# Branch A of a merged encoder block: the pieces with the last pair of its first two blocks put behind all pieces without it

## The chip, the cores and the metric

The kernel runs on all 8 cores of one Trainium2 chip. Each core computes 128 of the 1024 rows of the output, alone, from its own copy of the context it needs; all cores run the same program on the same weights. The metric is the device time in microseconds of the slowest core.

## The reference

One residual block with two attention branches. Everything is float32.

```
h    = rmsnorm(x, norm_gain)                       # 1024 x 2048
proj = h @ w_in                                    # q, k, v, z of A; q, k, v, z of B; gates g_a, g_b
att_a = chunked_relbias_attention(q_a, k_a, v_a)   # 16 heads of 64, a chunk and 8 before it
u_a  = (silu(z_a) * att_a) @ w_branch_a            # 1024 -> 2048
att_b = sliding_window_sink_gqa(q_b, k_b, v_b)     # 16 heads of 64, 2 key heads
u_b  = (silu(z_b) * att_b) @ w_branch_b
mixed = sigmoid(g_a) * u_a + sigmoid(g_b) * u_b    # 1024 x 2048
y    = rmsnorm(x + mixed @ w_out, final_gain)
```

## The kernel before

The weights come as one long row of pieces of 128 x 1024 floats (512 KB). For every piece SP issues one transfer (L730), ACT copies it to the reduced type as `w_hi` (L673), DVE subtracts to get `w_lo` (L678), and PE multiplies: three products for each pair of operands (L805 high by high, L806 high by low, L807 low by high), so a piece of 2 x 512 columns is six matmuls. There are 10 raw buffers by this time (5 `raw`, 5 `raw_late`) and four split ones (`SPLIT`): the transfer of piece g waits until DVE has split piece g-10, and ACT's copy of piece g waits until PE has used piece g-4. ACT and DVE split three pieces ahead of PE (`LEAD`).

All engines walk through the same steps in the same order. In step g, ACT and DVE first split piece g+3 and then do what the stages of this step ask of them; PE first multiplies piece g and then does its part of the stages. Each engine works strictly in its own order, so a stage that waits holds back the splits behind it:

```
def tick(g, stages):
    ...
    if g + LEAD < PIECES:
        split(g + LEAD)
    for s in stages:
        if s[0] != "own_out":
            run(s)
```

Three parts follow one another at the end.

- The last projection steps, with the attention of the last pair of heads (pair 7) of branch A: `v_turn 7`, `values A 7` and `gated_hi`, `gated_lo A 7` stand in steps 1, 3 and 4 of the next part.
- Branch A, ten pieces (`A_TICKS`), t = 0 to 9 here. Each entry is an output block r of 512 columns and the first of two pairs of heads; block 0 and 1 have only their last two pairs left, (0, 6) and (1, 6), block 2 and 3 have all eight. A piece with pairs 6 and 7 needs `head_lo` of pair 7 (L1442). When a block has its last piece, `u_out r` on DVE multiplies it by its gate (L1471) and adds branch B (L1477). `mix_turn r` transposes the mixed block: four transposes on PE (L1027), a copy `mix_hi` on ACT (L1229), a subtraction `mix_lo` on DVE (L1297).
- The output projection, 32 pieces (`OUT_PIECES`), called out 0, out 1 and so on here. The first eight need the transposed block 0 alone; block 1 is needed from out 8 on. Ahead of out 0, PE waits for both `u_out 0` and `u_out 1`, and for `mix_lo` of block 0:

```
pe.wait_ge(u_taken, 2)
...
if t < OUT_EARLY or r == 0:

    pe.wait_ge(turn_taken, TURN["mix_turn", kt0 * P // HALF] + 1)
```

Every transposition shares one bank, so `mix_turn 1` on PE also waits until `mix_lo` of block 0 has been read out.

Of the kernel before, what the change touches and what calls it, by code (L numbers as in the profile page):

```python
# [140 lines left out]
assert len(AT) == len(STEPS) == 2 * len(TILES) + OWN_PIECES * (len(GROUPS) - 1) + 4 * BR_PIECES + EARLY_BLOCKS * EARLY_PIECES  # L141


A_TICKS = [(2, 0), (2, 2), (2, 4), (3, 0), (3, 2), (0, 6), (1, 6), (3, 4), (2, 6), (3, 6)]
A_DONE = [A_TICKS.index((r, BKT - OWN_KT)) for r in range(OUT_BLOCKS)]
BRANCH_TICKS = len(A_TICKS)
AT_OUT = AT_BRANCH + BRANCH_TICKS
# [44 lines left out]
def stage_table():  # L192
# [3 lines left out]
    def put(step, pos, *stages):  # L196

        if len(step) == 2:
# [125 lines left out]
    put(("kv", 11, 1), 3, ("a_turn", 7, 1), ("own_out", 15))  # L324

    branch = {1: [("v_turn", 7)], 3: [("values", A, 7)], 4: [("gated_hi", A, 7), ("gated_lo", A, 7)],
              5: [("u_out", 0)], 6: [("u_out", 1)], 7: [("mix_turn", 0)], 9: [("mix_turn", 1)]}
    out = {4: [("u_out", 2)], 9: [("u_out", 3)], 12: [("mix_turn", 2)], 15: [("mix_turn", 3)]}
    for r, done in enumerate(OUT_DONE):
        if r == OUT_PARTS - 1:  # L330
            out.setdefault(done, []).append(("y_base",))
# [3 lines left out]


HEAD_STAGES, STAGES, BRANCH_STAGES, OUT_STAGES = stage_table()


# [94 lines left out]
def build(nc, ext_rows, x_t, x_own, gain, final_gain, weights, table_a, table_b, sinks, sel_a, sel_b, far_mask, near_mask,  # L434
          ident_in, out):

    with ExitStack() as ctx:
# [363 lines left out]
        def _(pe):  # L801
# [260 lines left out]

            for t, (r, kt0) in enumerate(A_TICKS):
                g = AT_BRANCH + t
# [501 lines left out]
def weight_pieces(w_in, w_branch_a, w_branch_b, w_out):  # L1566
# [18 lines left out]
    def block_piece(w, r, kt0):  # L1585
        part = w.reshape(-1, P, w.shape[-1])[kt0:kt0 + OWN_KT, :, r * HALF:(r + 1) * HALF]
        return part.transpose(1, 0, 2).reshape(1, P, COLS)
# [14 lines left out]
    for what, n, o in STEPS:  # L1602
# [5 lines left out]
        else:  # L1608
            pieces.append(block_piece(w_branch_b if what == "bb" else w_branch_a, n, OWN_KT * o))
    for r, kt0 in A_TICKS:  # L1610
        pieces.append(block_piece(w_branch_a, r, kt0))
# [43 lines left out]
```

## Time and profile before

| | |
|---|---|
| median of three timed runs | 613.4 us (595.79, 613.40, 613.69) |
| span of the profiled execution, core 0 (slowest) | 594.8 us |
| the timed run nearest to it | 595.79 us, 1.0 us more than its span |
| spans of the eight cores | 586.4 to 594.8 us |
| PE busy on core 0 | 578.4 us, 97% |
| DVE busy, ACT busy | 436.4 us (73%), 374.3 us (63%) |
| moved by DMA | 133.91 MB, mean 225 GB/s |

The profile holds one execution. Its times count from the first instruction of the core; the time of the whole execution is not on the page, and the nearest timed run is set beside the span for it. "Busy" is a share of the whole span, so it says little about the last 70 us, which have limits of their own.

### The profile page before, as it was taken

To read this page: it belongs to the slowest core of one execution; us is meant where nothing else is said; L and a number is where in the kernel's file an instruction comes from. 1 tells how busy PE (TensorE), PEld (TensorE's weight loads), DVE (VectorE), ACT (ScalarE), POOL (GpSimd) and SP (SyncE) were. 2 spreads that over 40 slices of the span, in tenths; PEclk is the share of its full clock that TensorE was granted. 3 is DMA by queue.
4 is the path that set the end of the run, shared out by engine and by line. 5 is a ranking of instruction groups with operands and counts; after the bars stand their busy time and mean duration, and the time that the engine had idled before them with its cause. 6 is when DMAs were issued, how large, how long until landed. Compare 5 with 4: busy or idle time off the path is not lost.

```text
span 594.8 us, 8322 instructions; the slowest of 8 cores (586.4 to 594.8 us)
## 1 busy us (share of the span) xinstructions
PE 578.4 (97%) x3176; PEld 503.3 (85%) x3176; DVE 436.4 (73%) x561; ACT 374.3 (63%) x476; POOL 66.2 (11%) x55
## 2 busy tenths in 40 slices
PE   7999999999999999999999999999999999999994
PEld 6887889988888889888898888988889888878864
DVE  3988557866868776786866786766687577599985
ACT  5855435766568566656675777556656556677775
POOL 0654400000301000003002201000000000000012
PEclk8999999999999999999999999999999999999998
DMA  8995347568557565757597657868886976899991
GB/s 223 323 318 197 106 161 190 185 222 264 177 147 220 201 198 185 243 143 207 179 222 162 220 166 251 286 198 266 237 264 208 303 248 223 256 336 341 320 336 74
DMA packets 42535, 133.91 MB, mean 225 GB/s; under 512 B 5184, under 2 KB 9728, under 8 KB 42368
## 3 DMA queue, kind: packets, MB, share of 16 engines
q1 hardware_dynamic: 38176, 129.19, 68.2%
q10 hardware_dynamic: 4320, 4.20, 4.5%
q8 instruction: 25, 0.41, 0.3%
q14 instruction: 14, 0.11, 0.1%
HBM read 132.27 MB, written 1.10 MB: 224 GB/s over the span
## 4 chain that ended last, share of the span: by engine, by line
PE 81%; DMA 8%; DVE 5%; ACT 3%; issue 1%; SPq 0%; DVEq 0%; ACTq 0%
PE ps L866 28%; PE ps L805 15%; PE ps L807 15%; PE ps L806 15%; DMA raw<-weights_in 8%; PE ps L915 4%; DVE w_lo L678 3%; ACT w_hi L673 1%; PE ps L975 1%; DMA raw_late<-weights_in 1%; PE ps L982 1%; PE ps L935 1%; DVE k_cross L1388 0%; PE ps L948 0%; DVE sig L1471 0%
## 5 line engine op out<-in xcount | busy, mean ns | idle before, releaser
L678 DVE TENSOR_TENSOR w_lo<-raw,w_hi 128x1024 fp32r<-128x1024 f32 (+1 forms) x205 | 257.0, 1267 | 81.9 <-ACT w_hi L673 79.0
L673 ACT ACTIVATE w_hi<-raw 128x1024 fp32r<-128x1024 f32 (+1 forms) x205 | 213.5, 1055 | 119.1 <-PE ps L807 54.1
L805 PE MATMUL ps<-w_hi,x_hi 128*128 128x512 f32 x336 | 134.3, 400 | 3.3 <-DVE w_lo L665 3.3
L806 PE MATMUL ps<-w_lo,x_hi 128*128 128x512 f32 x336 | 131.9, 392 | 0.0
L807 PE MATMUL ps<-w_hi,x_lo 128*128 128x512 f32 x336 | 131.8, 392 | 0.0
L866 PE MATMUL ps<-x_hi,w_hi 128*128 128x320 f32 x384 | 88.2, 311 | 1.1 <-DVE w_lo L678 1.0
L866 PE MATMUL ps<-x_hi,w_lo 128*128 128x320 f32 x384 | 87.5, 309 | 0.0
L866 PE MATMUL ps<-x_lo,w_hi 128*128 128x320 f32 x384 | 87.4, 309 | 0.0
L805 PEld LDWEIGHTS ps<-w_hi,x_hi 128*128 128x128 f32 x336 | 63.5, 189 | 16.6 <-DVE w_lo L665 3.4
L807 PEld LDWEIGHTS ps<-w_hi,x_lo 128*128 128x128 f32 x336 | 63.4, 189 | 13.9
L806 PEld LDWEIGHTS ps<-w_lo,x_hi 128*128 128x128 f32 x336 | 63.6, 189 | 11.4 <-issue 0.2
L866 PEld LDWEIGHTS ps<-x_hi,w_hi 128*128 128x128 f32 x384 | 64.5, 188 | 3.2 <-DVE w_lo L678 1.8
L866 PEld LDWEIGHTS ps<-x_hi,w_lo 128*128 128x128 f32 x384 | 64.2, 188 | 0.0
L866 PEld LDWEIGHTS ps<-x_lo,w_hi 128*128 128x128 f32 x384 | 64.2, 188 | 0.0
L1556 POOL TENSOR_TENSOR bias_a<-bias_a,near_sb 128x256 f32<-128x256 f32 x16 | 13.2, 847 | 231.7 <-DMA bias_a<-ext_rows 231.7
L678 DVE TENSOR_TENSOR w_lo<-raw_late,w_hi 128x1024 fp32r<-128x1024 f32 x23 | 28.6, 1261 | 4.7 <-ACT w_hi L673 4.7
L1544 POOL TENSOR_TENSOR square_sum<-square_sum,square 128x640 f32<-128x640 f32 x14 | 28.6, 2041 | 22.8 <-ACT square L1128 22.4
L673 ACT ACTIVATE w_hi<-raw_late 128x1024 fp32r<-128x1024 f32 x23 | 24.1, 1058 | 10.6 <-DMA raw_late<-weights_in 7.4
L805 PE MATMUL ps<-w_hi,mix_hi 128*128 128x512 f32 (+1 forms) x80 | 28.9, 361 | 1.2 <-DVE w_lo L678 0.9
L1551 POOL TENSOR_TENSOR bias_b<-bias_b,near_sb 128x256 f32<-128x256 f32 x16 | 16.9, 1076 | 117.2 <-DMA bias_b<-ext_rows 117.2
L807 PE MATMUL ps<-w_hi,mix_lo 128*128 128x512 f32 (+1 forms) x80 | 27.9, 348 | 0.0
L806 PE MATMUL ps<-w_lo,mix_hi 128*128 128x512 f32 (+1 forms) x80 | 27.8, 348 | 0.0
(153 smaller groups left out, 719.5 us busy)
## 6 DMA issues: line engine op xcount, KB each, us to landing
raw<-weights_in SPq DMA_DIRECT2D x204, 512.0 KB, 5.9
raw_late<-weights_in SPq DMA_DIRECT2D x23, 512.0 KB, 11.2
x_land<-x_t_in SPq DMA_DIRECT2D x16, 320.0 KB, 8.9
bias_a<-ext_rows ACTq DMA_DIRECT2D x14, 128.0 KB, 5.4
bias_b<-ext_rows ACTq DMA_DIRECT2D x14, 128.0 KB, 5.6
residual<-x_own_in SPq DMA_DIRECT2D x1, 1024.0 KB, 11.3
raw<-weights_in SPq DMA_DIRECT2D x2, 256.0 KB, 6.9
z_t<-final_gain_in SPq DMA_DIRECT2D x2, 256.0 KB, 7.0
```

What stands on the lines that cost most here:

```text
L673: nc.scalar.activation(w_hi[:, g % SPLIT, part], raw_piece(g)[:, part], ACT.Copy).then_inc(hi_ready, 1)
L678: nc.vector.tensor_tensor(w_lo[:, g % SPLIT, part], raw_piece(g)[:, part], w_hi[:, g % SPLIT, part].bitcast(F32), ALU.subtract).then_inc(l ...
L805: nc.tensor.matmul(out_ap, s_hi, m_hi, start=first, stop=False, skip_group_check=shared)
L806: nc.tensor.matmul(out_ap, s_hi, m_lo, start=False, stop=False, skip_group_check=shared)
L807: return nc.tensor.matmul(out_ap, s_lo, m_hi, start=False, stop=last, skip_group_check=shared)
L866: mm = nc.tensor.matmul(ps[:, KV_BANK + h, :HALF_CTX], w[:, g % SPLIT, cols], x[:, kt, h * HALF_CTX:(h + 1) * HALF_CTX], start=(kt == 0 an ...
L915: mm = nc.tensor.matmul(ps[:, bank_of(h), :width], q, k[:, cols], start=(n == 0), stop=(n == 1))
L935: mm = nc.tensor.transpose(T[:, u * P:(u + 1) * P], tok[:, u * P:(u + 1) * P], ident[:, :])
L975: mm = nc.tensor.transpose(T[:, j * P:(j + 1) * P], probs[:, j * P:(j + 1) * P], ident[:, :])
L1544: nc.gpsimd.tensor_tensor(square_sum[:, (kt + 1) % 2], before, square[:, kt % 2], ALU.add)\
L1551: last = nc.gpsimd.tensor_tensor(bias_b[:, a], bias_b[:, a], near_sb[:, B], ALU.add)
L1556: last = nc.gpsimd.tensor_tensor(bias_a[:, a, FAR:], bias_a[:, a, FAR:], near_sb[:, A], ALU.add)
```

## The change

In `A_TICKS`, the piece (3, 4) moves from place 7 to place 5, ahead of (0, 6) and (1, 6), which move to places 6 and 7. Thus two pieces instead of one lie on PE between `values A 7` and the first piece that needs pair 7. `u_out 0` and `u_out 1` go from steps 5 and 6 to steps 6 and 7, `mix_turn 0` from step 7 to step 8, and `mix_turn 1` from step 9 of this part to the step of out 1. The order of the pieces in memory follows `A_TICKS`; their number, size and buffers stay.

```
-A_TICKS = [(2, 0), (2, 2), (2, 4), (3, 0), (3, 2), (0, 6), (1, 6), (3, 4), (2, 6), (3, 6)]
+A_TICKS = [(2, 0), (2, 2), (2, 4), (3, 0), (3, 2), (3, 4), (0, 6), (1, 6), (2, 6), (3, 6)]
...
     branch = {1: [("v_turn", 7)], 3: [("values", A, 7)], 4: [("gated_hi", A, 7), ("gated_lo", A, 7)],
-              5: [("u_out", 0)], 6: [("u_out", 1)], 7: [("mix_turn", 0)], 9: [("mix_turn", 1)]}
-    out = {4: [("u_out", 2)], 9: [("u_out", 3)], 12: [("mix_turn", 2)], 15: [("mix_turn", 3)]}
+              6: [("u_out", 0)], 7: [("u_out", 1)], 8: [("mix_turn", 0)]}
+    out = {1: [("mix_turn", 1)], 4: [("u_out", 2)], 9: [("u_out", 3)], 12: [("mix_turn", 2)], 15: [("mix_turn", 3)]}
```

## Rows read from the trace of the kernel before

**Rows 1.** Spans and granted TensorE clock of two of the eight cores.

```profile
core 0: 594.8 us, clock 0.994
...
core 3: 586.4 us, clock 0.996
```

**Rows 2.** Windows of core 0, busy us by engine, granted clock, DMA share, GB/s.

```profile
510.00:520.00 10.00, 9.03 (x56) 8.08 (x55) 5.88 (x8) 6.04 (x8) 0.00 (x0) 1.00 0.99 295
...
560.00:570.00 10.00, 10.00 (x54) 8.24 (x53) 8.14 (x8) 6.85 (x8) 0.00 (x0) 1.00 0.97 307
570.00:580.00 10.00, 9.13 (x36) 5.91 (x35) 8.91 (x9) 7.63 (x11) 1.84 (x2) 1.00 0.92 338
```

**Rows 3.** Timeline of PE on core 0: start us, us, instruction, [idle before].

```profile
529.91 0.39 PE L807 MATMUL ps<-w_hi,head_lo 128*128 128x512 f32 x1
531.21 0.47 PE L805 MATMUL ps<-w_hi,head_hi 128*128 128x512 f32 x1 [0.92 <-DVE head_lo L1442]
...
532.67 0.40 PE L805 MATMUL ps<-w_hi,head_hi 128*128 128x512 f32 x1
...
534.05 0.39 PE L805 MATMUL ps<-w_hi,head_hi 128*128 128x512 f32 x1
...
535.42 0.60 PE L1027 MATMUL ps<-ident,sig 128*128 128x128 f32 x4
...
538.63 0.60 PE L1027 MATMUL ps<-ident,sig 128*128 128x128 f32 x4
538.99 0.47 PE L805 MATMUL ps<-w_hi,mix_hi 128*128 128x512 f32 x1
```

**Rows 4.** Timeline of DVE on core 0, same columns.

```profile
530.78 0.28 DVE L1442 TENSOR_TENSOR head_lo<-z_t,head_hi 128x128 fp32r<-128x128 f32 x1
531.48 1.23 DVE L678 TENSOR_TENSOR w_lo<-raw,w_hi 128x1024 fp32r<-128x1024 f32 x1 [0.41 <-ACT w_hi L673]
532.88 0.69 DVE L1471 TENSOR_TENSOR sig<-ps,sig 128x512 f32<-128x512 f32 x1 [0.17 <-PE ps L807]
533.60 0.69 DVE L1477 TENSOR_TENSOR sig<-sig 128x512 f32<-128x512 f32 x1
534.21 1.22 DVE L678 TENSOR_TENSOR w_lo<-raw_late,w_hi 128x1024 fp32r<-128x1024 f32 x1
535.35 0.68 DVE L1471 TENSOR_TENSOR sig<-ps,sig 128x512 f32<-128x512 f32 x1
...
536.68 1.22 DVE L678 TENSOR_TENSOR w_lo<-raw_late,w_hi 128x1024 fp32r<-128x1024 f32 x1
537.81 0.68 DVE L1297 TENSOR_TENSOR mix_lo<-ps,mix_hi 128x512 fp32r<-128x512 f32 x1
538.41 2.35 DVE L678 TENSOR_TENSOR w_lo<-raw_late,w_hi 128x1024 fp32r<-128x1024 f32 x2
...
541.28 1.21 DVE L678 TENSOR_TENSOR w_lo<-raw_late,w_hi 128x1024 fp32r<-128x1024 f32 x1
```

**Rows 5.** Timeline of ACT on core 0, same columns.

```profile
532.93 1.06 ACT L673 ACTIVATE w_hi<-raw_late 128x1024 fp32r<-128x1024 f32 x1 [1.48 <-PE ps L807]
...
536.06 0.60 ACT L1229 ACTIVATE mix_hi<-ps 128x512 fp32r<-128x512 f32 x1 [0.68 <-PE ps L1027]
```

**Rows 6.** Waits on core 0, 520 to 595 us: total us, times, longest.

```profile
ACT w_hi L673 <- DMA raw<-weights_in: 4.4, 8, 1.4
...
ACT w_hi L673 <- DMA raw_late<-weights_in: 3.7, 6, 1.2
```

**Rows 7.** DMA issues of core 0 in 534 to 542, then 542 to 550 us: median us to landing.

```profile
raw_late<-weights_in SPq DMA_DIRECT2D x4, 512.0 KB, 8.0
...
raw<-weights_in SPq DMA_DIRECT2D x5, 512.0 KB, 12.0
```

**Rows 8.** Windows of core 2, then of core 3, columns as in Rows 2.

```profile
572.00:576.00 4.00, 3.40 (x15) 2.37 (x14) 3.36 (x3) 2.63 (x3) 1.66 (x1) 1.00 0.99 390
...
572.00:576.00 4.00, 3.85 (x28) 3.49 (x27) 3.69 (x4) 2.71 (x3) 1.47 (x1) 1.00 0.24 93
```

## The prediction

> **What bounds the kernel now.** I read the spans of the cores first, since the slowest alone sets the time. Core 0 needs 594.8 us, core 3 only 586.4, at the same clock [rows 1]: two cores with the same work differ by 8.4 us, so something other than the work bounds the slow one. The windows of core 0 say what: from 510 to 570 us its DMA engines are full (a share of 0.99 in the first of the six windows of 10 us, 0.97 in the last, 0.92 in the one behind them) while they move some 300 to 340 GB/s [rows 2]. In that stretch PE, DVE and ACT work at the pace at which pieces land. The waits agree: between 520 and 595 us ACT stands 4.4 + 3.7 = 8.1 us, in 8 + 6 waits, before a piece that has not landed [rows 6]. So on core 0 the end is set by a transfer queue that never runs empty: the last piece lands when all bytes are through, whatever PE did in between.
>
> The change edits a place before that, at 529 to 542 us. There I read the timelines of PE, DVE and ACT side by side [rows 3, 4, 5]. PE issues six matmuls in 534.05 - 532.67 = 1.38 us, 0.23 each, so piece t = 4 is issued by 529.91 + 0.23 = 530.14. The next piece, (0, 6), begins at 531.21, released by `head_lo`: a gap of 1.07 us, which the view counts as 0.92 of idle time [rows 3]. This is the wait that the change aims at. The second thing to see is DVE in the same stretch: from 531.48 on it has only 0.17 us of idle time up to the end of the rows; each split takes it 537.81 - 536.68 = 1.13 us, a `u_out` 534.21 - 532.88 = 1.33, a `mix_lo` 538.41 - 537.81 = 0.60 when more work follows at once [rows 4]. DVE is full. And third, `mix_lo` of block 0 ends at 537.81 + 0.68 = 538.49, and PE's `mix_turn 1`, which waits for it, starts at 538.63, 0.14 later: PE has no reserve there [rows 3, 4].
>
> **The change, part by part.**
>
> *The stall goes.* Behind t = 4 PE takes (3, 4). Its pairs 4 and 5 are long done, and its split, three steps ahead of it, lies before `head_lo` in DVE's order. So it runs 530.14 to 531.51 without a gap. `head_lo` is issued at 530.78 and released PE at about 531.2 [rows 3, 4], 0.3 us before (0, 6) wants it. (0, 6) runs 531.51 to 532.88, (1, 6) to 534.26, (2, 6) to 535.63. Before, t = 6 started at 532.67; now at 531.51: 1.16 us are won on PE (the gap of 1.07, and 0.09 by which the first matmul behind a gap is longer). From below the gain could be 0.9, the counted idle time; I take 1.16.
>
> *DVE does not follow.* The split of piece 8 stays at 531.48 to about 532.7, since its copy waits for t = 4. The copy of piece 9 waits for t = 5; before it started at 532.93 for a t = 5 that ended at 532.67, 0.26 later [rows 3, 5], now at 531.77, done 532.83. DVE's own order is now one split further before each `u_out`: split 9 from 532.86 to 533.99; `u_out 0` to 535.32 (532.88 + 1.33 = 534.21 before); split 10 to 536.45; `u_out 1` to 537.78; split 11 to 538.91; then `mix_lo` of block 0, 538.91 to 539.59. Before it ended at 538.49: it is 1.10 us later, one split, since the stall on PE had cost DVE only the 0.17 us [rows 4].
>
> *The cover of the turn goes.* `mix_turn 0` on PE comes behind t = 8 at 535.63, with `u_out 0` done at 535.32, so it does not wait; it takes 0.35. t = 9 then runs to about 537.45. Before, two pieces (2.76 us) lay between `mix_turn 0` and the wait for `mix_lo`, now one. ACT's copy is no problem: it started 0.64 us behind the turn before [rows 3, 5], so it ends at about 536.9; it is DVE's queue that makes `mix_lo` late. PE waits from 537.45 to 539.59 + 0.14 = 539.73: a new gap of 2.28 us in place of the one of 1.07.
>
> *`mix_turn 1` moves.* It stood between t = 9 and out 0 and took 538.99 - 538.63 = 0.36 us [rows 3]. Now it stands behind out 1, where `u_out 1` is long done, and out 8 is the first to want it, six pieces or 8 us later; its copy (0.60) and `mix_lo` (0.60) lie under PE's pieces. It costs the same 0.36 on PE, merely later. Behind it on ACT is queued the copy of piece 15 (for out 5), and on DVE its split; by the same replay that split ends at about 546.0, and PE reaches out 5 at 547.1. It hides; without this cover it would cost the missing part of 1.1 us.
>
> *Sum on PE of core 0.* Out 0 starts at 539.73 instead of 538.99 (+0.74), with `mix_turn 1` still to do (+0.36): +1.10 us. Bounds: if ACT, DVE and PE interleave more kindly, -1.16; if both `u_out` and the turn each wait once more behind a split (1.13), +2.2.
>
> *SP's queue.* A transfer is issued when DVE has split the piece ten before. Splits 9 and 10 come 1.35 and 1.36 us earlier than before (534.21 to 532.86, 536.68 to 535.32), split 11 comes 0.63 earlier (538.41 to 537.78), split 12 equal, and those of out 4 to 7 about 1.2 later. Does the queue run empty? Transfers issued between 534 and 542 us land a median of 8.0 us after issue, those between 542 and 550 us 12.0 us [rows 7]. At 0.524 MB and 338 GB/s [rows 2] a piece takes 1.55 us, so five to eight pieces are under way. A delay of 1.2 us takes less than one of them: no DMA time is lost. With the same bytes and no empty moment the last landing stays. The 1.10 us then come out of ACT's 8.1 us of waits for landings [rows 6] and cost nothing. SP has nothing moved, and POOL's work lies elsewhere.
>
> *The faster cores.* Core 3 is 8.4 us ahead; the 1.1 us may be fully on its path and make it 587.5. That is still 7.3 us below core 0.
>
> **A rule of the skill weighed.** In the last microseconds bandwidth is shared: while core 3 had almost stopped loading (a share of 0.24 and 93 GB/s from 572 to 576 us), core 2 beside it moved 390 GB/s [rows 8] against 338 or less in the full windows of core 0 [rows 2]. The Trainium skill, HBM Reference, Specifications, says that the two cores of a pair share the bandwidth of their domain and that a core streaming alone gets well above the share; these rows agree. It speaks against this change, if slightly: by it a neighbour that loads for longer takes rate from core 0 (rival 4, +0.2 us), by a fixed rate nothing changes.
>
> **Sum.** 594.8 + 0.0 = 594.8 for the span, with 1.0 around it 595.8, the lowest run. The other two timed runs are 3% above it, and their median of 613.4 is what I apply the difference to: 613.4. What differs 2% or less can't be told from no change by the measurement of this kernel.
>
> **The rivals.**
> 1. *The queue holds (forecast).* +0.0, from -0.3 to +0.3. For it: the DMA share of 0.97 to 0.99 and ACT's 8.1 us. Against: the share of 0.92 from 570 to 580 us, in which the last pieces land. 613.4. Chance 0.60.
> 2. *PE's delay reaches the end, slower.* `mix_lo` waits behind one more split, and the 1.10 us are handed through to the last piece. This decides if the waits for landings of the slowest core are below 1.1 us in all, or if a core bound by PE is the slowest; 8.1 us speak against it. 614.5, with the upper bound 615.6. Chance 0.18.
> 3. *The removed stall reaches the end, faster.* This needs DVE to do `mix_lo` early enough, and DVE-paced issues that bring landings forward: -1.16, so 612.2. DVE's lack of idle time and the full queue both speak against it. Chance 0.10.
> 4. *Shared bandwidth.* Cores that end early end their loads 1.1 us later, and the late neighbour has the higher rate for so much less time: (390 - 338) / 338 x 1.1 = +0.2 us, so 613.6. Chance 0.07.
> 5. *The change does something else:* the order of pieces brings another wait, of a size that I don't see. Chance 0.05, of which 0.02 faster by over 2% and 0.03 slower.
>
> **Range and chances.** Cases 1 to 4 lie within 1.2 us below and 2.2 above nothing, all within 2%: 0.95. The timed runs before run from 595.79 to 613.69, and either end may be the median of three; the range is therefore 595.79 - 1.2 = 594.6 to 613.69 + 1.5 = 615.2.
>
> **What the profile after would show.** Right: no gap on PE before (0, 6), and `head_lo` done first; a gap of about 2.3 us before out 0, released by `mix_lo`; `mix_lo` of block 0 behind the split of piece 11; `mix_turn 1` behind out 1 with nobody waiting for it; the DMA share of the slowest core still near 1 from 510 to 570 us; ACT's waits for landings there about 1 us less. Wrong: ACT no longer waiting for landings on the slowest core and PE late by 1 us to the end (case 2); PE early in the output part and landings earlier (case 3); a time 2% or more off, with the clock or the DMA rate of a stretch changed.

## The result and the profile after

In six timed runs each, the changed kernel took a median of 615.39 us (613.47 to 617.59), the kernel before 613.52 us (595.79 to 615.42). The ratio on record is 1.0318, interval [1.0249, 1.0388], but it can't be read as the price of the change: in most runs of either kernel some pairs of cores are granted a lower TensorE clock for some 160 us early on (0.81 from about 17 to 176 us on core 4 of the profile below) and end about 18 us later than the others, no run of the changed kernel happened to be free of it, and one of before was (595.79). Two later comparisons, with 14 runs of the changed kernel beside 23 of before and with 13 beside 30, gave 1.0026 [1.0007, 1.0045] and 1.0015 [0.9986, 1.0044]. By these the change costs 0.9 to 1.5 us of 596; the second interval alone also allows no change at all. I also compare the spans of single cores at full clock, which each run lists; their differences are given with a 95% interval that takes the cores as independent, so it is rather too narrow. "The later core" is the one of a pair of neighbours (0 and 1, 2 and 3, and so on) that ends later in its run; the time of the kernel is set by one of these.

The profiled execution of the changed kernel has these spans. Core 4 is one of the cores with the lower clock; core 7 is read below, since it is at full clock and ends within 0.2 us of core 0 of before [rows 1].

```profile
core 0: 590.3 us, clock 0.994
...
core 4: 611.7 us, clock 0.944
...
core 7: 595.0 us, clock 0.991
```

The timeline of PE on core 7 (start us, us, instruction, idle before it) answers to [rows 3]. The first row is the last matmul of t = 4, the second the first of t = 5, now (3, 4): nothing lies between, where before there was the gap of 0.92. The gap is now before out 0, and it is 2.19.

```profile
529.64 0.39 PE L807 MATMUL ps<-w_hi,head_lo 128*128 128x512 f32 x1
529.87 0.39 PE L805 MATMUL ps<-w_hi,head_hi 128*128 128x512 f32 x1
...
535.40 0.63 PE L1027 MATMUL ps<-ident,sig 128*128 128x128 f32 x4
...
537.02 0.40 PE L807 MATMUL ps<-w_hi,head_lo 128*128 128x512 f32 x1
539.61 0.58 PE L805 MATMUL ps<-w_hi,mix_hi 128*128 128x512 f32 x1 [2.19 <-DVE mix_lo L1297]
...
540.41 0.63 PE L807 MATMUL ps<-w_hi,mix_lo 128*128 128x512 f32 x1
540.84 0.63 PE L805 MATMUL ps<-w_hi,mix_hi 128*128 128x512 f32 x1
...
543.33 0.40 PE L805 MATMUL ps<-w_hi,mix_hi 128*128 128x512 f32 x1
...
544.02 0.60 PE L1027 MATMUL ps<-ident,sig 128*128 128x128 f32 x4
```

The rows behind 539.61 show something that before has nowhere: the matmuls of out 0 are 0.43 us apart (540.41 to 540.84) instead of 0.23, and their own time is 0.63 instead of 0.39. The windows of core 7 and then of core 1 (busy us of PE, weight loads, DVE, ACT, GpSimd, then granted clock, DMA share, GB/s) name it: behind the gap core 7 is granted half its clock, the 1.2 GHz level, and makes 6 matmuls in 2 us; core 1, with the same gap, stays at the full one.

```profile
540.00:542.00 2.00, 2.00 (x6) 1.61 (x5) 1.73 (x2) 0.00 (x0) 0.00 (x0) 0.50 0.91 330
```

```profile
540.00:542.00 2.00, 2.00 (x9) 1.65 (x10) 2.00 (x2) 0.39 (x1) 0.00 (x0) 1.00 0.99 313
```

DVE on core 7 answers to [rows 4]. It has `head_lo` done at 530.79, 0.4 us before (0, 6) begins at about 531.23. Then both `u_out` stand behind one more split each, and `mix_lo` of block 0 begins at 538.77, directly behind the split of piece 11.

```profile
530.51 0.28 DVE L1442 TENSOR_TENSOR head_lo<-z_t,head_hi 128x128 fp32r<-128x128 f32 x1
...
533.84 0.69 DVE L1471 TENSOR_TENSOR sig<-ps,sig 128x512 f32<-128x512 f32 x1
...
536.31 0.69 DVE L1471 TENSOR_TENSOR sig<-ps,sig 128x512 f32<-128x512 f32 x1
537.03 0.69 DVE L1477 TENSOR_TENSOR sig<-sig 128x512 f32<-128x512 f32 x1
537.64 1.22 DVE L678 TENSOR_TENSOR w_lo<-raw_late,w_hi 128x1024 fp32r<-128x1024 f32 x1
538.77 0.68 DVE L1297 TENSOR_TENSOR mix_lo<-ps,mix_hi 128x512 fp32r<-128x512 f32 x1
```

In the output part of core 7, PE stands once for a piece, 0.4 us near the end. The waits from 520 to 596 us (total us, times, longest) show no wait of ACT for a landing, where [rows 6] had 8.1 us of them. The DMA share is 0.96 to 1.02 in the windows of 10 us from 510 to 570 us, as the prediction said.

```profile
ACT w_hi L673 <- PE ps L807: 10.7, 23, 3.8
ACT mix_hi L1229 <- PE ps L1027: 3.4, 4, 1.2
...
PE ps L805 <- DVE mix_lo L1297: 2.2, 1, 2.2
...
PE ps L805 <- DVE w_lo L678: 0.4, 1, 0.4
```

### The profile page after: what moved, and what is told of

Its sections match the earlier page's. It is cut to its first block, busy times and chain, and to the rows that moved or that the text cites. A ratio compares the mean times of both kernels' runs of the same rounds, so it can differ in the third digit from the quotient of the medians.

```text
span 611.7 us, 8322 instructions; the slowest of 8 cores (588.9 to 611.7 us)
## 1 busy us (share of the span) xinstructions
PE 597.8 (98%) x3176; PEld 522.2 (85%) x3176; DVE 435.5 (71%) x561; ACT 374.4 (61%) x476; POOL 66.2 (11%) x55
## 4 chain that ended last, share of the span: by engine, by line
PE 90%; DMA 3%; DVE 3%; ACT 2%; issue 1%; SPq 0%; DVEq 0%; ACTq 0%
PE ps L866 28%; PE ps L805 18%; PE ps L807 18%; PE ps L806 18%; PE ps L915 4%; DVE w_lo L678 2%; DMA x_land<-x_t_in 1%; PE ps L975 1%; ACT w_hi L673 1%; DMA raw<-weights_in 1%; DMA raw_late<-weights_in 1%; PE ps L982 1%; PE ps L935 1%; PE ps L948 0%; PE ps L1016 0%
## 5 line engine op out<-in xcount | busy, mean ns | idle before, releaser
L805 PE MATMUL ps<-w_hi,x_hi 128*128 128x512 f32 x336 | 139.1, 414 | 1.5 <-DVE w_lo L665 1.2
L806 PE MATMUL ps<-w_lo,x_hi 128*128 128x512 f32 x336 | 136.6, 407 | 0.0
L807 PE MATMUL ps<-w_hi,x_lo 128*128 128x512 f32 x336 | 136.5, 406 | 0.0
L866 PE MATMUL ps<-x_hi,w_hi 128*128 128x320 f32 x384 | 89.9, 316 | 0.4 <-DVE w_lo L678 0.3
L805 PEld LDWEIGHTS ps<-w_hi,x_hi 128*128 128x128 f32 x336 | 66.9, 199 | 15.8 <-issue 2.1
L807 PEld LDWEIGHTS ps<-w_hi,x_lo 128*128 128x128 f32 x336 | 66.9, 199 | 14.3
L806 PEld LDWEIGHTS ps<-w_lo,x_hi 128*128 128x128 f32 x336 | 67.0, 199 | 11.8 <-issue 0.3
L866 PEld LDWEIGHTS ps<-x_hi,w_hi 128*128 128x128 f32 x384 | 66.3, 194 | 2.6 <-DVE w_lo L678 1.1
L866 PEld LDWEIGHTS ps<-x_lo,w_hi 128*128 128x128 f32 x384 | 65.9, 194 | 0.0
L866 PEld LDWEIGHTS ps<-x_hi,w_lo 128*128 128x128 f32 x384 | 65.9, 194 | 0.0
L805 PE MATMUL ps<-w_hi,mix_hi 128*128 128x512 f32 (+1 forms) x80 | 28.8, 360 | 2.6 <-DVE mix_lo L1297 2.2
```

Of the source, the lines that this page charges most:

```text
L805: nc.tensor.matmul(out_ap, s_hi, m_hi, start=first, stop=False, skip_group_check=shared)
L806: nc.tensor.matmul(out_ap, s_hi, m_lo, start=False, stop=False, skip_group_check=shared)
L807: return nc.tensor.matmul(out_ap, s_lo, m_hi, start=False, stop=last, skip_group_check=shared)
L866: mm = nc.tensor.matmul(ps[:, KV_BANK + h, :HALF_CTX], w[:, g % SPLIT, cols], x[:, kt, h * HALF_CTX:(h + 1) * HALF_CTX], start=(kt == 0 an ...
```

## The experiments

The theories by the letters that the expectations use. P: the delay of PE goes through to the end. Q: the full transfer queue holds the end and swallows it. S or O: the new order of the pieces costs by itself. V: DVE's own full row of work sets the stretch from 530 to 550 us. G: the removed stall is a gain. H: PE's work is the bound, and only the time in which PE really stood for a landing is slack.

### The changed kernel again

Edit: none, twice.

> The changed kernel itself, timed again beside the kernel before. Theory P (the delay passes through PE): the cores that set the time run late by some 18 us, their weights have landed, and they are bound by PE in the output part. The new gap of 2.2 us before out 0 in place of one of 0.9, and mix_turn 1 after it, cost them 1.1 us, and where the matmuls behind the gap run at the 1.2 GHz level another 1.7 us; the median comes out 1.1 to 2.8 us above before, a ratio of 1.002 to 1.005. Theory Q (transfers hold the end, the difference seen is only a difference of which runs were drawn): 0.0, ratio 1.000, once both kernels have drawn as many undisturbed runs. Theory S (the new order itself makes more cores lag): ratio near 1.03 again, with no run of the changed kernel near 596.

> The changed kernel a third time, on whatever chip this is, to see whether the 1.0 to 1.4 us that undisturbed cores lose repeat. Theory V: spans of undisturbed cores 1.0 to 1.4 us above the kernel before, ratio of times 1.001 to 1.003. Rival: the first was this chip's chance, 0.0.

Measured: ratio 1.0026 [1.0007, 1.0045] and 1.0015 [0.9986, 1.0044]. Cores at full clock span 592.3 us against 590.9 (+1.4 ± 0.6), and 591.9 against 590.7 (+1.2 ± 0.6). The changed kernel has runs at 595.8 and 596.2 us, so theory S falls. The loss repeats and lies where P put it. The two comparisons taken together, the earlier core of each pair loses 1.8 ± 0.4 us and the later one 0.9 ± 0.3. Of the 24 cores in the three profiles of the changed kernel, 12 have the stretch at 1.2 GHz behind the gap. In none of the eleven profiles of other kernels here does any core; their longest gap on PE in this part is 1.30 us.

What this stretch costs can be read inside one profile. I call the time from the first matmul of out 0 to the last high-by-high one (L805) the output part. First core 0 of the changed kernel, which has the low clock, then core 2, which has not:

```profile
534.70 0.47 PE L805 MATMUL ps<-w_hi,mix_hi 128*128 128x512 f32 x1 [2.20 <-DVE mix_lo L1297]
...
582.32 0.28 PE L805 MATMUL ps<-w_hi,mix_hi 128*128 128x256 f32 x1
```

```profile
534.88 0.47 PE L805 MATMUL ps<-w_hi,mix_hi 128*128 128x512 f32 x1 [2.20 <-DVE mix_lo L1297]
...
580.93 0.28 PE L805 MATMUL ps<-w_hi,mix_hi 128*128 128x256 f32 x1
```

That is 47.62 us against 46.05. Over the cores of the three profiles that have the full clock early on, the nine with the stretch take 47.55 to 47.65 us, the eleven without it 45.73 to 47.09, on average 46.24: about 1.4 us of the low clock arrive at the end of the output part.

### A delay of PE by itself, 4.5 and 2.3 us

```
+            for _ in range(20):                     # 10 in the second
+                nc.tensor.matmul(ps[:, KV_BANK + 1, :], head_hi[:, A, 0], head_hi[:, A, 0:4]..., start=True, stop=True)
             pe.wait_ge(u_taken, 2)
```

> The kernel before with twenty such matmuls between t = 9 and out 0, 20 x 0.227 = 4.5 us of PE work with no gap and no other change: it measures how much of a delay of PE at this place reaches the end. Theory P: all of it on the cores that set the time, +4.5 us (ratio 1.007). Theory Q: ACT's 8.1 us of waits for landings swallow it, +0.0 to +0.5 us.

> The kernel before with ten unread matmuls ahead of out 0, 10 x 0.227 = 2.27 us of PE work; twenty of them (4.54 us) cost undisturbed cores 3.9 us. Theory H (PE's own queue of work is the bound and the transfers give only the gaps in which PE stood): a core's slack is the time by which its output part is longer than 45.3 us, 0 to 2.8 us, 1.2 us on average; the ten cost 1.4 to 2.0 us on average, most on the earlier core of a pair. Theory Q (ACT's 8 us of waits for landings are slack): 0.0 to 0.3 us.

Measured on cores at full clock: twenty cost 594.9 - 590.9 = 3.95 ± 0.75 us of 4.54, ten cost 591.9 - 590.7 = 1.26 ± 0.54 us of 2.27 (time: 1.0011 [0.9986, 1.0036]). The earlier core of each pair of neighbours loses 1.93 ± 0.46 us by the ten, the later 0.59 ± 0.45; by the twenty they lose 4.49 and 3.41. So the first 2.3 us pass to a half, and the next 2.3 as a whole, within the noise: the slack is some 1 us on the mean core, 1.1 to 1.7 on the later one of a pair and 0.1 to 0.3 on the earlier, not 8. The output part says the same: the eight cores of before take 45.28 to 48.10 us for it, 46.57 on average and core 0 48.01; the four cores at full clock with the twenty matmuls all take 45.5. Core 2 of the run with twenty shows where the waits for landings went. First its PE timeline, then its waits from 530 to 597 us.

```profile
538.33 4.81 PE L1085 MATMUL ps<-head_hi 128*128 128x512 f32 x20
542.98 0.39 PE L805 MATMUL ps<-w_hi,mix_hi 128*128 128x512 f32 x1
...
588.46 0.28 PE L805 MATMUL ps<-w_hi,mix_hi 128*128 128x256 f32 x1
```

```profile
ACT w_hi L673 <- PE ps L807: 12.6, 23, 4.4
```

ACT now waits 12.6 us for PE to free a buffer and no longer for a landing, so ACT's waits did take up the delay, as I had said. The landings did not move either. The DMA issues of the last two weights of core 2 (count, size, median us to landing), in the kernel before and with the twenty: issued at about 566.5 and 567.8 us before, and at 570.5 and 571.7 with the twenty, 4 us later. They land at about 579.3 and 580.6 before, at 579.5 and 580.7 with the twenty.

```profile
raw_late<-weights_in SPq DMA_DIRECT2D x2, 512.0 KB, 12.8
```

```profile
raw_late<-weights_in SPq DMA_DIRECT2D x2, 512.0 KB, 9.0
```

But the core ends at 596.4, where core 2 of before ended at 593.4. The output part of core 2 of before:

```profile
538.27 0.48 PE L805 MATMUL ps<-w_hi,mix_hi 128*128 128x512 f32 x1
...
585.50 0.28 PE L805 MATMUL ps<-w_hi,mix_hi 128*128 128x256 f32 x1
```

It begins 542.98 - 538.27 = 4.71 us later with the twenty and takes 45.48 us instead of 47.23. So 1.75 us of the 4.71 are taken up and 2.96 are left, and the core ends 3.0 us later. PE had not been waiting for most of the time in which ACT waited.

### The gap filled

The same ten matmuls in the changed kernel, where they lie in the gap of 2.2 us. Out 0 begins no later for them: from the last matmul of t = 4 to out 0 it is 9.96 to 9.97 us on every core, with the ten and without.

> The changed kernel with ten matmuls that nobody reads (head_hi by head_hi, 128 x 512, into a bank that out 0 overwrites) between t = 9 and the waits before out 0: 10 x 0.227 = 2.3 us of PE work in the gap of 2.2 us. They cost at most 0.2 us by themselves. Theory P: the matmuls behind the gap stay at 0.227 us on every core, the 1.7 us of the low clock go away on the cores that had it, and 1.1 us against before stay: median 0.5 to 1.5 us below the changed kernel. Theory Q: the same time as the changed kernel. Theory S: the same as the changed kernel.

> The changed kernel with ten unread matmuls in the gap before out 0, a second time, for a closer value of what the low clock behind the gap costs. Undisturbed cores 0.7 us below the changed kernel as in the first, that is 1.6 us times the share of cores (5 in 8) that showed it; rival: no difference, the first was chance.

```profile
533.75 2.45 PE L1085 MATMUL ps<-head_hi 128*128 128x512 f32 x10
536.10 0.47 PE L805 MATMUL ps<-w_hi,mix_hi 128*128 128x512 f32 x1
...
536.88 0.40 PE L805 MATMUL ps<-w_hi,mix_hi 128*128 128x512 f32 x1
```

The fill ends as out 0 begins, and the matmuls of out 0 are at 0.23 again, on all 16 cores of the two profiles. Cores at full clock are 0.7 ± 0.8 and 0.3 ± 0.6 us above before (time of the second: 1.001 [0.9987, 1.0033]), where the changed kernel was 1.4 and 1.2 above. The difference of 0.7 to 0.9 us is what half of the cores at 1.4 to 1.6 us each would give; one such difference alone would not be clear of noise. The two comparisons taken together, the earlier core of a pair loses 0.9 ± 0.5 us against before and the later one -0.1 ± 0.4, where in the changed kernel the later one lost 0.9 ± 0.3. So on the later cores the delay of PE by itself costs nothing that is seen, and their loss comes with the low clock.

### The later mixing undone, the new order kept

```
-              6: [("u_out", 0)], 7: [("u_out", 1)], 8: [("mix_turn", 0)]}
+              6: [("u_out", 0)], 7: [("u_out", 1), ("mix_turn", 0)]}
```

> The changed kernel with mix_turn 0 back in step 7 (behind u_out 1), all else as changed: the later mixing is undone, the new order of the pieces stays. Theory V (DVE sets this stretch; PE only has room for the stall): PE stands about 1 us ahead of mix_turn 0 for u_out 0, out 0 starts with no gap of 2.2 us and no matmuls at the low clock; spans of undisturbed cores as in the kernel before, within 0.3 us, and 1.0 to 1.5 us below the changed kernel. Theory O (the order of the pieces costs by itself): as slow as the changed kernel. Theory G (the removed stall is a gain of its own): 1.0 us below the kernel before.

Measured: 1.0001 [0.9974, 1.0027]; cores at full clock 590.7 against 590.7 (0.0 ± 0.6). On PE of core 4 the win of 1.2 us turns into a wait for `u_out 0` ahead of `mix_turn 0`, and out 0 starts without one:

```profile
536.55 0.63 PE L1027 MATMUL ps<-ident,sig 128*128 128x128 f32 x4 [1.29 <-DVE sig L1477]
...
539.77 0.39 PE L805 MATMUL ps<-w_hi,mix_hi 128*128 128x512 f32 x1
```

So the order of the pieces by itself neither costs (O) nor gains (G) the 1 us that these theories asked for. From the last matmul of t = 4 to out 0 it is 8.97 to 9.00 us on all eight cores, where before had 9.03 to 9.08: DVE comes to the same point at almost the same time (V).

### One part alone: mix_turn 1 behind out 1

```
-              5: [("u_out", 0)], 6: [("u_out", 1)], 7: [("mix_turn", 0)], 9: [("mix_turn", 1)]}
-    out = {4: [("u_out", 2)], ...
+              5: [("u_out", 0)], 6: [("u_out", 1)], 7: [("mix_turn", 0)]}
+    out = {1: [("mix_turn", 1)], 4: [("u_out", 2)], ...
```

> The kernel before with one part of the change alone: mix_turn 1 behind out 1. Theory V: DVE does the same work in the same stretch, PE's four transposes are done 2.8 us later, 0.0 within 0.3 us against before. Theory O: 0.0 as well. If the later mix_turn 1 were the cost, some +1 us.

Measured: cores at full clock 591.0 against 590.7 (+0.3 ± 0.9); no ratio of times is on record. Nothing is seen, but 1 us could hide here.

### DVE's order mended, then relieved

`late_mix_fixed` starts from the changed kernel:

```
-              6: [("u_out", 0)], 7: [("u_out", 1)], 8: [("mix_turn", 0)]}
+              6: [("u_out", 0)], 8: [("mix_turn", 0), ("u_out", 1)]}
...
-            pe.wait_ge(u_taken, 2)
...
-                if kt0 == 0 and Y_BANKS[r] == U_BANKS[2]:
-                    pe.wait_ge(u_taken, 3)
+                if kt0 == 0 and Y_BANKS[r] in U_BANKS[:3]:
+                    pe.wait_ge(u_taken, U_BANKS.index(Y_BANKS[r]) + 1)
...
+                for s in stages:                       # on DVE, ahead of split(g + LEAD)
+                    if s == ("mix_turn", 0):
+                        run(s)
```

> The changed kernel, with DVE's mix_lo of block 0 ahead of its split of piece 11, u_out 1 behind mix_turn 0, and the wait for u_out 1 only where its bank is written again (out 6). By my replay out 0 starts at about 537.7 instead of 539.7, so the gap before it is 0.2 us, and with mix_turn 1 behind out 1 PE is 1.0 us ahead of the kernel before. Theory P: 1.0 us below before (ratio 0.998) and 2 to 4 us below the changed kernel, no matmuls at the low clock. Theory Q: the same time as both. Theory S: as slow as the changed kernel, since the order of the pieces is the same.

Measured: 1.0005 [0.9982, 1.0028]; cores at full clock 591.3 against 590.9 (+0.3 ± 0.7). The gap before out 0 is gone (`mix_lo` in the first row below is behind only two splits and one `u_out` of this stretch), and out 0 begins 7.9 us behind the last matmul of t = 4, 1.16 earlier than before, yet the 1.0 us ahead of before did not come. DVE of core 1:

```profile
532.23 0.69 DVE L1296 TENSOR_TENSOR mix_lo<-ps,mix_hi 128x512 fp32r<-128x512 f32 x1 [0.30 <-ACT mix_hi L1228]
532.83 1.22 DVE L678 TENSOR_TENSOR w_lo<-raw_late,w_hi 128x1024 fp32r<-128x1024 f32 x1
533.97 0.69 DVE L1470 TENSOR_TENSOR sig<-ps,sig 128x512 f32<-128x512 f32 x1
...
537.57 1.22 DVE L678 TENSOR_TENSOR w_lo<-raw,w_hi 128x1024 fp32r<-128x1024 f32 x1
538.70 0.68 DVE L1296 TENSOR_TENSOR mix_lo<-ps,mix_hi 128x512 fp32r<-128x512 f32 x1
539.30 3.49 DVE L678 TENSOR_TENSOR w_lo<-raw,w_hi 128x1024 fp32r<-128x1024 f32 x3
```

From 532.23 on every row begins where the one ahead of it ends: DVE is full, and what PE starts earlier it loses while it waits for the splits behind: from out 0 to the last high-by-high matmul core 1 takes 580.03 - 533.07 = 46.96 us, core 2 of the changed kernel 580.93 - 534.88 = 46.05.

```profile
533.07 0.47 PE L805 MATMUL ps<-w_hi,mix_hi 128*128 128x512 f32 x1
...
580.03 0.28 PE L805 MATMUL ps<-w_hi,mix_hi 128*128 128x256 f32 x1
```

`fixed_pool` takes three of DVE's sums away and gives them to GpSimd:

```
+                    if r:                            # u_out r on DVE, ahead of its sum
+                        return
...
+            for r in range(1, OUT_BLOCKS):           # on GpSimd
+                pool.wait_ge(u_taken, r + 1)
...
+                nc.gpsimd.tensor_tensor(sig[:, A, r], sig[:, A, r], sig[:, B, r], ALU.add).then_inc(mixed_ready, 1)
```

> late_mix_fixed with the sums of u_out 1, 2 and 3 (L1477, 0.61 us of DVE each) done by GpSimd: DVE has 1.8 us less to do in its full stretch. Theory V: the 0.9 us that late_mix_fixed gives back behind out 1, waiting for splits, go away, so that undisturbed cores end 0.7 to 1.0 us below the kernel before; late landings may take part of it on the later core of a pair. Rival: GpSimd's sums slow DVE or PE waits for them, no gain over late_mix_fixed.

Measured: 1.0011 [0.9991, 1.0031]; +0.1 ± 0.6 us. The rival held, in both of its halves. Timelines of DVE, of GpSimd and of PE on core 0:

```profile
534.08 3.42 DVE L679 TENSOR_TENSOR w_lo<-raw_late,w_hi 128x1024 fp32r<-128x1024 f32 x2
537.43 1.21 DVE L679 TENSOR_TENSOR w_lo<-raw,w_hi 128x1024 fp32r<-128x1024 f32 x1
```

```profile
534.24 2.18 POOL L1571 TENSOR_TENSOR sig<-sig 128x512 f32<-128x512 f32 x1 [91.16 <-DVE sig L1471]
```

```profile
536.57 0.63 PE L1028 MATMUL ps<-ident,sig 128*128 128x128 f32 x4 [1.00 <-POOL sig L1571]
```

Two splits take 3.42 us where they took 2.35 [rows 4]: one of them stood 1.07 us beside GpSimd's sum of 2.18. DVE gave up 0.61 us of work and got 1.07 us of delay. That agrees with the Trainium skill, SBUF — State Buffer, in its list of terms: VectorE and GpSimd lock one pair of ports against each other for a whole instruction. The second split ends at 537.50, about a split's 1.13 us behind the end of the sum at 536.42. And PE stands 1.0 us ahead of `mix_turn 1` for the same sum, on all eight cores.

### Less to load, and the same load later

`no_residual` leaves out the residual of the result: 32 KB are loaded instead of 1 MB, and y adds the gate's tile instead.

```
-            sp.dma_start(residual[:, :, :]..., x_own).then_inc(residual_ready, 16)
+            sp.dma_start(residual[:, 0, :64], x_own[:, :64]).then_inc(residual_ready, 16)
```

> The kernel before without the load of the residual, 1 MB in the full stretch (32 KB of it are still loaded, and the sum of y takes the gate's tile instead, so this part of the result is left out): it measures what transfers cost at the end. 1 MB at 338 GB/s is 3.1 us of transfer time. Theory H: the earlier core of a pair gains 0 to 0.5 us, the later one the 1 to 2.5 us that it waits for landings, the time of the kernel falls by 1 to 2 us. Theory Q: the later core is bound by transfers alone and gains the whole 3.1 us.

Measured: 0.9953 [0.993, 0.9976], which is 2.8 us (1.4 to 4.2); cores at full clock -1.0 ± 0.6 us on average, the later of each pair -1.3, the earlier -0.6. Theory Q wanted the whole 3.1 us on the later cores. So landings do cost something on the late cores, and since the time is that of the latest core it gains most. On core 0 ACT then has no wait for a landing among its longer ones:

```profile
ACT w_hi L673 <- PE ps L807: 8.4, 23, 1.5
```

`residual_late` loads the same 1 MB in four parts, behind the steps of out 10, 14, 17 and 18, and y waits for its own part.

```
+                if t in (10, 14, 17, 18):
+                    r = (10, 14, 17, 18).index(t)
+                    sp.dma_start(residual[:, r], x_own[:, r * HALF:(r + 1) * HALF]).then_inc(residual_ready[r], 16)
```

> The kernel before with the 1 MB of the residual in four loads of 256 KB, issued behind the steps of out 10, 14, 17 and 18 instead of as one load ahead of out 0: the same bytes, the last of them behind all weights. Leaving them out gained 2 us of time and 1.0 us on the mean undisturbed core. Theory H: most of that, since the weights come up to 3 us earlier and the residual has until the end: 0.5 to 1 us on undisturbed cores, 1 to 2 us of time, ratio 0.997 to 0.999, most on the later core of a pair. Rival: the same bytes in the same stretch, 0.0; or y waits for its part of the residual and it is 1 us slower.

Measured: 1.0012 [0.9987, 1.0038]; +0.7 ± 0.7 us. My expectation missed. On core 4, ACT waits once for 2.98 us, for the weight issued right behind the second part of the residual:

```profile
577.13 1.06 ACT L673 ACTIVATE w_hi<-raw 128x1024 fp32r<-128x1024 f32 x1 [2.98 <-DMA raw<-weights_in]
```

On seven of the eight cores ACT has such a wait of 2.6 to 3.4 us; on the eighth the longest is 1.26. Why it is that long is not shown.

## Why the prediction was wrong

**The replay of the stretch was right.** The stall before (0, 6) is gone on all eight cores, the new gap is 2.18 to 2.20 us on all of them, `head_lo` is done first, `mix_lo` of block 0 lies behind the split of piece 11, `mix_turn 1` behind out 1 holds nobody up. The new gap was put at 2.28 us and is 2.19. The sum on PE was +1.10: from the last matmul of t = 4 to out 0 it was 538.99 - 529.91 = 9.08 [rows 3] and is 539.61 - 529.64 = 9.97 (on the eight cores 9.03 to 9.08 and 9.96 to 9.97), and `mix_turn 1` with its 0.36 is still to come: +1.25.

**The step that failed** is the last one of SP's queue: "The 1.10 us then come out of ACT's 8.1 us of waits for landings [rows 6] and cost nothing". The landings did not move, but ACT works three pieces ahead of PE. Its waits use up that lead and are not time in which PE stands. The row that counts was in front of me: PE busy 10.00 us of 10 from 560 to 570 on the core that I called bound by transfers, and 9.13 in the next window [rows 2]. Even that share hides short stands, since a matmul is shown as 0.39 us long and the next starts 0.23 behind it; the length of the output part shows them. On core 0 of before it went from 538.99 [rows 3] to this row:

```profile
587.00 0.28 PE L805 MATMUL ps<-w_hi,mix_hi 128*128 128x256 f32 x1
```

That is 48.01 us, against 45.28 on core 6, the shortest: a slack of 2.7 us on core 0 and of 1.3 on the mean core, where I had counted 8.1. Measured, ten unread matmuls of 2.27 us cost the mean core 1.26, twenty of 4.54 cost 3.95.

The first premise failed with it. Of the 8.4 us between cores 0 and 3 I said that the full queue at the end made them; but core 3 began out 0 at 533.36 us and core 0 at 538.99, so 5.6 of them were there before the output part. What made those is not shown.

**Which rival happened.** Rival 2 has the right mechanism for the earlier core of each pair: with the gap filled, it loses 0.9 ± 0.5 us by the delay. On the later cores, which set the time, the delay by itself is taken up (-0.1 ± 0.4), as the forecast had it, though out of a slack of 1.1 to 1.7 us; what they lose, 0.9 ± 0.3, comes with the low clock, which no rival had. That rival 2's price of 1.1 us lies near the measured 1.2 to 1.4 ± 0.6 is luck: part of the delay was taken up, and the clock filled the difference.

**A term was missing.** I priced the gap at its length alone. On 12 of 24 cores the matmuls behind it ran at the 1.2 GHz level, six to eight of them at 0.43 instead of 0.23 us, up to 1.6 us in all. PE had stood for 2.2 us; behind the gaps of 0.92 before, and of 1.29 in the kernel with the early turn, no core did. The Trainium skill, TensorE: Matmul & The Clock Gate, Part 1, says that the clock gate halves the rate after idleness and looks at moments that don't depend on the program; that the same gap lowers the clock on some cores and not on others agrees with it. The forecast did name a changed clock as a sign of being wrong, for a time 2% or more off, but gave it no price.

**The end of the range.** 615.2 was 613.69 + 1.5, although the upper bound of rival 2 was 615.6. The median of 615.39 is 0.2 us above the range: 1.9 above the median of before. A delay of 1.25 us and a low clock of up to 1.6 can give such an amount on a core that waits for no landing. But the first comparison does not show that they did: in four of the six runs of the changed kernel, twelve cores have a mean clock of 0.98 and end at 592.7 to 598.1 us, and in its 27 later runs no core does. In the one profile with such cores, cores 2 and 3 of `fixed_pool`, the granted clock is 0.81 from about 543 us to the end. How much of the 1.9 us is of this kind stays open, and so does what brings it on. The ratio of 1.0318 was no effect of the change (the repeats gave 1.0026 and 1.0015).

**What stayed open.** By the output parts in the profiles the low clock brings about 1.4 us to the end on a core that has it. By the spans of many runs, the filled gap gives the later cores back 1.0 ± 0.5 us, which is a difference of two small numbers from chips that are in part different. Whether `mix_turn 1` costs nothing or 0.3 us can't be told.

## What to carry to other kernels

Before a wait of a feeding engine is counted as slack, look at the engine that it feeds: only the time in which that one stood can take up a delay. Where several cores do the same work, the length of the same part on the fastest of them shows how much that is on the others. Where an engine is full, a stall removed on another engine gains nothing unless the full one gets less to do or perhaps gets its work in a better order (the order tried here gained nothing). Two short gaps are not the same as one long: a gap that grows past what a kernel has shown so far gets a price for the clock behind it.

## What the runs showed of the hardware

PE's granted clock fell to the 1.2 GHz level behind an idle time of 2.2 us on 12 of 24 cores, never behind one of 1.3 us or less in this part in eleven other profiles of eight cores each. Ten unread matmuls in that idle time kept it at the full one, on 16 of 16 cores. A granted clock of 0.81 came in two places: on pairs of neighbours early on (cores 4 and 5 of the changed kernel, from about 17 to 176 us), and on one pair of `fixed_pool` from about 543 us to the end. A sum of two 128 x 512 tiles took GpSimd 2.18 us and held up a subtraction of DVE by 1.07 us. With 256 KB loads put among the 512 KB ones of one queue, ACT waited 2.6 to 3.4 us on seven of eight cores for the weight behind the second of them.
